# A recurrent stage built anew: convolution taps from PSUM, edges added apart, output products spread over two halves

### Which function is being tuned?

```python
h = x
h = h + 0.5 * swiglu_ffn(rmsnorm(h), w_in, w_out)        # FFN1, d_ff = 2816
u = rmsnorm(h)
y = u @ rg_w_in + rg_b_in                                # (S, 2048)
gate, xb = split(y); gate = gelu(gate, approximate=True)
xb = causal_depthwise_conv(xb, conv_w, conv_b)           # 4 taps along the sequence
g = sigmoid(block_diagonal(xb, gate_w) + gate_b)         # 4 blocks of 256 -> 512
gate_x, gate_a = split(g)
a = exp(8 * gate_a * log_sigmoid(lam))
b = sqrt(1 - a*a) * (gate_x * xb)
hh = associative_scan(a, b)                              # h_t = a_t h_(t-1) + b_t
h = h + (hh * gate) @ rg_w_out + rg_b_out
h = h + 0.5 * swiglu_ffn(rmsnorm(h), ...)                # FFN2
# then shared K/V, FFN, differential attention, FFN, final rmsnorm
```

### What was edited?

The convolution reads the PSUM bank in place of a buffer in SBUF. ACT writes the last tap with bias and weight (x1), and DVE adds the other three taps, each shifted, so that the first one to three columns of a block lack the columns of the block before. POOL works these edge terms out for four chunks at once (ed) and adds them to three columns (in ca). There are four cast buffers XCB in place of two, twelve HG buffers in place of eight, and eight buffers of squares in the norm after the stage's first two blocks. Steps of each half follow one list (SLOT), with second entry 1 or 2 for a half further on, and the output products of a block are issued four in each of two halves. The steps of half 0 (PRE) are placed inside the last part of FFN1. At the start, 28 and 8 matmuls of 384 columns whose result nobody reads are added (spin), the first loads wait for one another, and the order of the first products is another.

```diff
+        yield "spin", 28
         for st in norm1(0, 0):
             yield st
+        yield "spin", 8
         for st in n2(0, 0):
             yield st
-        for tb in range(1, NTB):
-            early = tb > 1
+        for m in first[:3]:
+            yield "up", 0, m, 0
+        for st in norm1(0, 1):
+            yield st
+        for st in n2(0, 1, 0, 4):
+            yield st
+        yield "up", 0, first[3], 0
+        for st in n2(0, 1, 4, 8):
+            yield st
+        for tb in range(2, NTB):
             yield "up", 0, first[0], tb - 1
-            if not early:
-                yield "up", 0, first[1], 0
             for c in range(4):
                 yield "sq", 0, tb, c
-            yield "up", 0, first[1 if early else 2], tb - 1
+            yield "up", 0, first[1], tb - 1
             for c in range(4):
                 yield "nm", 0, tb, c, 7
                 yield "sq", 0, tb, c + 4
             for c in range(4, KD):
                 yield "nm", 0, tb, c, 7
             yield "rt", 0, tb, 7
-            if early:
-                yield "up", 0, first[2], tb - 1
+            yield "up", 0, first[2], tb - 1
...
 
+POINTS = [(tb, kind, n) for tb in (1, 2, 3) for kind, n in [("b", 0)] + [("d", n) for n in range(KD)] + [("u", n) for n in range(1, 4)] if tb < 3 or kind != "u"]
+PRE = [(11, 'xm', 0, 0), (11, 'x1', 0, 0), (11, 'cv', 0, 0), (15, 'xm', 0, 1), (15, 'x1', 0, 1), (15, 'cv', 0, 1), (20, 'xm', 0, 2), (21, 'x1', 0, 2), (22, 'cv', 0, 2), (25, 'xm', 0, 3), (27, 'x1', 0, 3), (30, 'cv', 0, 3), (29, 'ca', 0, 0), (31, 'ca', 0, 1), (31, 'ca', 0, 2), (31, 'ca', 0, 3), (32, 'ed', 2), (32, 'xm', 1, 0), (32, 'gt', 0, 0), (31, 'xm', 1, 1), (32, 'gt', 0, 1)]
+
...
+    def pre(*at):
+        if s == 0 and at in POINTS:
+            for st in PRE:
+                if POINTS[min(st[0], len(POINTS) - 1)] == at:
+                    yield st[1:] + ((6,) if st[2] == 0 else (st[3],) if st[1] == "xm" else ()) if st[1] in ("xm", "x1", "cv") else st[1:]
+
...
+SLOT = [('gb', 0, 0), ('th', 0, 0), ('u', 0, 0), ('gb', 0, 1), ('u', 0, 1), ('cv', 1, 0), ('om', 0), ('ge', 0, 0), ('th', 0, 1), ('gt', 0, 2), ('x1', 1, 0), ('gt', 0, 3), ('oe', 0), ('ge', 0, 1), ('gb', 0, 2), ('x1', 1, 1), ('cv', 1, 1), ('om', 1), ('ca', 1, 0), ('gb', 0, 3), ('th', 0, 2), ('u', 0, 2), ('th', 0, 3), ('u', 0, 3), ('oe', 1), ('om', 2), ('xm', 1, 2), ('ge', 0, 2), ('ca', 1, 1), ('gt', 1, 1), ('oe', 2), ('om', 3), ('xm', 1, 3), ('ex', 0, 0), ('lm', 0, 0), ('ge', 0, 3), ('n2', 2), ('sc', 0, 0), ('x1', 1, 2), ('sc', 0, 1), ('gt', 1, 0), ('cv', 1, 2), ('hg', 0, 0), ('ex', 0, 1), ('oe', 3), ('hg', 0, 1), ('x1', 1, 3), ('cv', 1, 3), ('xm', 2, 0), ('ca', 1, 2), ('ca', 1, 3), ('ed', 3), ('lm', 0, 1), ('sq', 0), ('sq', 1), ('sq', 2), ('sq', 3), ('nm',), ('sc', 0, 2), ('sc', 0, 3), ('xm', 2, 1), ('hg', 0, 2), ('n2', 3), ('hg', 0, 3)]
...
-            yield "oe", tb, 7, 6
+        outs = [((i - 2) // 2, 4 * (i % 2) + n) for n in range(4)] if i > 1 else []
+        normal = i // 2 - 2
+        for t in SLOT:
+            what = t[0]
+            if what in ("om", "oe"):
+                if outs:
+                    yield (what,) + outs[t[1]] + (7,)
+            elif what == "n2":
+                for st in side[:t[1]]:
+                    yield st
+                side = side[t[1]:]
+            elif what == "sq":
+                if i >= 4:
+                    yield "sq", 2, normal, 4 * (i % 2) + t[1]
+            elif what == "nm":
+                if i >= 4 and i % 2:
+                    for c in range(KD):
+                        yield "nm", 2, normal, c, 7
+                    yield "rt", 2, normal, 7
+                    side += n2(2, normal)
+            elif i + t[1] < NHALF:
+                if what == "ed":
+                    yield "ed", i + t[1] + 1 if t[1] == 1 else i + t[1]
+                elif what in ("gb", "ge"):
+                    yield what, i, t[2], 6 + t[2] % 2 if i < 2 else t[2] % 2 if i == NHALF - 1 else 6
+                elif what in ("xm", "x1", "cv"):
+                    yield what, i + t[1], t[2], t[2] % 2
+                else:
+                    yield what, i + t[1], t[2]
         if i == 6:
             for m in FGROUPS[0]:
                 yield "win", 1, m
...
     yield "up", 1, 0, 0
     yield "up", 1, 1, 0
+    for st in side:
+        yield st
+    for st in norm1(2, 2):
+        yield st
     for mo in range(KD):
         yield "om", 3, mo, 4 + mo % 3
         yield "oe", 3, mo, 4 + mo % 3
...
 
 def build_program():
...
 
         R0 = region("R0", 65536)
         R1 = region("R1", 65536)
-        R2 = region("R2", 78 * 1024 + 64)
...
         XCR = [view(R2, o, F32, (NB,)) for o in (69632, 71680, 73728, 16384, 65536, 67584, 77888)]
-        XCB = [view(R2, o, BF16, (NB,)) for o in (0, 4096)]
+        XCB = [view(R2, o, BF16, (NB,)) for o in (0, 4096, 75776, 76800)]
         AB = [view(R2, o, F32, (NB,)) for o in (49152, 51200, 53248, 55296)]
         GL = [view(R2, o, F32, (NB,)) for o in (18432, 36864, 38912, 10240)]
         QB = [view(R2, o, F32, (NB,)) for o in (8192, 12288)]
-        HG = [view(R2, o, BF16, (NB,)) for o in (1024, 2048, 3072, 5120, 6144, 7168, 14336, 15360)]
...
+        HST = view(R2, 77824, F32, (8,))
+        SQ8 = SQ + [view(R2, o, BF16, (NB,)) for o in (84032, 85056, 86080, 87104)]
 
...
             return (i, c - 1) if c else (i - 1, 3)
 
+        def squares(k, tb):
+            return SQ5 if k == 5 else SQ8 if k == 2 and tb < 2 else SQ
+
+        def slot(i):
+            return 4 * (i % 3)
+
         def final_down(s, tb):
             return (s, LAST, KD - 1, tb)
...
+                if what == "spin":
+                    for n in range(st[1]):
+                        matmul(PS(6, 0, 384), ONESM, C16.rearrange("p a b -> p (a b)"), True, True)
+                elif what == "nm":
...
-                    fill(bank, hist_out, (i, c))
+                    fill(bank, conved, (i, c))
...
                     q.wait_ge(wrg_in, 0)
...
+                            ins = matmul(PS(bank), WRG[:, n, kk, lo:lo + 128], XCB[kk + (c & 2)], kk == 0, kk == 1)
                     ins.then_inc(*gates_ps.up((i, c)))
                 elif what == "om":
...
-                    q.wait_ge(hg_done, (2 * tb + 1, 3))
+                    q.wait_all(hg_done, [(2 * tb + h, c) for h in range(2) for c in range(4)])
                     fill(bank, added, ("r", tb, mo))
                     for kc in range(KD):
-                        ins = matmul(PS(bank), WRO[:, kc, mo * 128:(mo + 1) * 128], HG[kc], kc == 0, kc == KD - 1)
+                        ins = matmul(PS(bank), WRO[:, kc, mo * 128:(mo + 1) * 128], HG[slot(2 * tb + kc // 4) + kc % 4], kc == 0, kc == KD - 1)
...
                         q.wait_ge(x_in[4 if (tb, c // 4) == (0, 1) else tb], 0)
-                    if c >= 4:
+                    if len(sq) == 8:
+                        if tb:
+                            q.wait_ge(summed, (k, 0, c))
+                        elif c < 4:
+                            q.wait_ge(summed, (1, NTB - 1, c + 4))
+                    elif c >= 4:
                         q.wait_ge(summed, (k, tb, c - 4))
...
                     q.wait_ge(expd, 0)
-                    act(dv("tmp", 0, 8), dv("tmp", 0, 8), AF.Ln, bias=1.0).then_inc(*expd.up(1))
-                elif what == "xe":
+                    act(dv("cbias", 0, 8), dv("cbias", 0, 8), AF.Ln, bias=1.0).then_inc(*expd.up(1))
+                elif what == "x1":
                     _, i, c, bank = st
                     ch = 4 * (i % 2) + c
                     q.wait_ge(x_ps, (i, c))
-                    if (i, c) != (0, 0):
-                        q.wait_ge(conved, chunk_before(i, c))
-                    act(XB[:, 3:3 + NB], PS(bank), AF.Identity, bias=cv("rg_b_in", 8 + ch)).then_inc(*x_sb.up((i, c)))
                     if (i, c) == (0, 0):
                         q.wait_ge(setup, 0)
-                    q.wait_ge(hist_in, (i, c))
-                    act(dv("hist", 3 * ch, 3), PS(bank, NB - 3, NB), AF.Identity, bias=cv("rg_b_in", 8 + ch)).then_inc(*hist_out.up((i, c)))
+                    q.wait_ge(edged, i)
+                    act(HIST[:, :, ch], PS(bank, NB - 3, NB), AF.Copy).then_inc(*hist_out.up((i, c)))
+                    at = 4 * i + c
+                    if at == 3:
+                        q.wait_ge(down, (0, 2, KD - 1, NTB - 1))
+                    if at == 4:
+                        q.wait_ge(mixed, (0, NFF - 1, NTB - 1))
+                    if at >= 7:
+                        q.wait_ge(scanned, divmod(at - 7, 4))
+                    act(XCR[at % 7], PS(bank), AF.Identity, bias=dv("cbias", ch), scale=cv("rg_conv_w", 24 + ch)).then_inc(*tapped.up((i, c)))
                 elif what == "th":
                     _, i, c = st
...
+                    _, i, c, bank = st
                     ch = 4 * (i % 2) + c
-                    at = 4 * i + c
-                    xc = XCR[at % 7]
-                    if at == 3:
```

(108 more changed lines are left out.)

58 lines of the change are left out of this document (32 added, 26 removed).

### Where does the old version spend its time?

How to read it: one execution, slowest core, us unless ns; L and a number is a source line. 1 busy time by engine, 2 the same in 40 slices (tenths; PEclk the granted TensorE clock), 3 DMA queues, 4 the chain that set the end, 5 groups by cost and what they waited for, 6 DMA issues and landing times.

```text
span 2818.3 us, 34061 instructions; the slowest of 8 cores (2810.7 to 2818.3 us)
## 1 busy us (share of the span) xinstructions
PE 2607.9 (93%) x13589; PEld 1236.4 (44%) x13832; DVE 1388.0 (49%) x2333; ACT 971.9 (34%) x1826; POOL 303.8 (11%) x581
## 2 busy tenths in 40 slices
PE   4999999877879999999999999888888899999997
PEld 1444444323334444444444444455555544444443
DVE  2524434697855234447442345765664644442346
ACT  3210013577751110143101115276767763101124
POOL 0000000033320000000000000122112300000000
PEclk9999999989989999999999999999999999999999
DMA  6331243100023311401323023410112601213203
GB/s 166 49 47 25 38 70 51 30 1 0 1 45 49 56 23 30 75 1 26 53 42 53 15 56 95 114 38 20 35 25 45 165 1 24 48 34 53 36 11 120
DMA packets 63070, 131.50 MB, mean 47 GB/s; under 512 B 7616, under 2 KB 19264, under 8 KB 62784
## 3 DMA queue, kind: packets, MB, share of 16 engines
q0 software_dynamic: 32272, 84.95, 18.3%
q1 hardware_dynamic: 30640, 44.37, 4.9%
HBM read 189.05 MB, written 16.78 MB: 73 GB/s over the span
## 4 chain that ended last, share of the span: by engine, by line
PE 79%; DVE 10%; ACT 5%; issue 3%; DMA 1%; SPq 1%; POOL 0%; another core or an unknown queue 0%; DVEq 0%; ACTq 0%
PE ps L851 79%; DVE R L1170 5%; ACT R L1011 3%; DVE R L1173 3%; ACT L1011 1%; DMA R<-xT 1%; DVE R L1166 1%; SPq L1514 1%; DMA R<-R 0%; POOL R L1471 0%; DVE R L1167 0%; DVE R L1345 0%; DVE R L1274 0%; DVE EC L1373 0%
## 5 line engine op out<-in xcount | busy, mean ns | idle before, releaser
L851 PE MATMUL ps<-R 128*128 128x512 bf16 (+3 forms) x13232 | 2555.1, 351 | 130.3 <-DVE R L1173 32.1
L851 PEld LDWEIGHTS ps<-R 128*128 128x128 bf16 (+1 forms) x13472 | 1205.9, 98 | 1455.0 <-issue 113.5
L1011 ACT ACTIVATE R<-ps 128x512 bf16<-128x512 f32 (+6 forms) x1117 | 556.9, 543 | 1623.2 <-PE ps L851 1592.1
L1173 DVE TENSOR_TENSOR R<-R,ps 128x512 bf16<-128x512 f32 x352 | 242.0, 687 | 917.7 <-ACT R L1011 916.9
L1170 DVE SCALAR_TENSOR_TENSOR R<-ps,R 128x512 f32<-128x512 f32 (+1 forms) x680 | 460.9, 684 | 177.7 <-PE ps L851 167.2
L1170 DVE SCALAR_TENSOR_TENSOR R<-R,EC 128x512 bf16<-128x512 f32 (+3 forms) x488 | 300.3, 665 | 49.3 <-ACT R L1011 44.8
L1011 ACT ACTIVATE R<-R 128x512 bf16<-128x512 f32 (+2 forms) x357 | 205.0, 614 | 133.4 <-DVE R L1170 81.5
L1401 POOL DMA_DIRECT2D R<-ffn_w_in x88 | 47.0, 536 | 1394.3 <-PE ps L851 1389.1
L851 PE MATMUL ps<-R,EC 128*128 128x512 bf16 (+1 forms) x229 | 85.9, 413 | 71.3 <-ACT R L1011 68.8
L1173 DVE TENSOR_TENSOR R<-ps,R 128x512 f32<-128x512 f32 x160 | 103.5, 685 | 94.3 <-PE ps L851 83.5
L1471 POOL TENSOR_TENSOR R<-R,EC 128x128 bf16<-128x128 bf16 x256 | 106.0, 430 | 379.6 <-ACT R L1011 376.3
(11 more groups left out here) (29 smaller groups left out, 192.4 us busy)
## 6 DMA issues: line engine op xcount, KB each, us to landing
R<-ffn_w_in POOLq DMA_DIRECT2D x88, 512.0 KB, 5.4
R<-ffn_w_out POOLq DMA_DIRECT2D x88, 256.0 KB, 9.5
h_spill<-R SPq DMA_DIRECT2D x4, 2048.0 KB, 11.7
R<-R SPq DMA_DIRECT2D x256, 32.0 KB, 1.9
R<-h_spill SPq DMA_DIRECT2D x4, 2048.0 KB, 18.4
R<-xT SPq DMA_DIRECT2D x3, 2048.0 KB, 26.5
outT<-R SPq DMA_DIRECT2D x6, 1024.0 KB, 4.2
R<-rg_w_in POOLq DMA_DIRECT2D x2, 2048.0 KB, 26.2
```

Of the source, the lines that this page charges most:

```text
L851: return q.go(e.matmul(out, lhsT, rhs, start=first, stop=final, skip_group_check=shared))
L1011: return q.go(e.activation(out, in_, func, bias=bias, scale=scale))
L1173: return q.go(e.tensor_tensor(out, in0, in1, op))
```

### How long did it take before?

| | before |
|---|---|
| median of 3 runs, us | 2823.4 (2822.36 to 2932.29) |
| profiled execution, us | 2819.94 (span of the slowest core 2818.3) |
| busy over the span | PE 93%, PE weight loads 44%, DVE 49%, ACT 34%, POOL 11% |
| granted PE clock, mean | 0.979 |
| 0 to 40 us | PE busy 7.83 us |
| 560 to 800 us (recurrent stage) | PE busy 176.3 us of 240, DVE 195.4, ACT 174.3 |
| 880 to 1400 us (FFN2) | PE busy over 99% |

### Did it help?

The kernel now needs 1.3% less time.

| | before | after |
|---|---|---|
| median, us | 2822.88 | 2785.59 |
| ratio | | 0.9869, 95% interval [0.985, 0.9889] |
| spans of the eight cores, profiled run, us | 2810.7 to 2818.3 | 2776.7 to 2782.9 |
| granted PE clock, mean | 0.978 to 0.979 | 0.980 to 0.983 |

The account below looks back on a forecast made before the run. No engine was taken as full around the recurrent stage: PE, DVE and ACT trade waits, chained by the single convolution buffer. Gains of 24 + 5 + 9 = 38 us lead from 2823 to about 2783; predicted 2782 us, range 2755 to 2812.

Parts of the forecast that it names:

- Start: At the kernel's start, loads in turn bring PE's real work 10 to 12 us forward, some returned later; 9 us taken.
- the added matmuls only fill idle time: At the start, the spins were claimed only to fill idle time; no gain was assigned to them.
- Seven halves: In the recurrent stage, each half was to fall from 31 us to 28, for 24 us in all.
- the single convolution buffer and DVE's first tap: In the recurrent stage, the buffer chains each chunk (PE waits 16.1 us, DVE 25.9); dropping the tap saves DVE 17 us.
- output products spread over two halves: In the recurrent stage, four output products a half instead of bursts every second half even out three engines' loads; no separate size.
- The table loads: In each half, a Gelu between the exponential groups adds two table loads, about 20 us of ACT over eight halves.
- Half 0 in FFN1: Half 0 of the recurrent stage, finished inside FFN1, gives 4 to 6 us more.
- Taps from PSUM: On DVE, the other three convolution taps may fall from a mean of 888 ns to near 683, up to 18 us.

### Why was the prediction right, and which of its steps were not?

The forecast was 2782 us in a range of 2755 to 2812, and the kernel took 2785.6. The sum was 24 us from the halves, 5 from half 0 and 9 from the start, 38 in all; measured were 37.3. Its terms hold nearly in size, part of the reason behind the largest does not, and one term was missing.

**The main cause.** Two thirds of the gain, 24 us, come from the new order of steps and the new convolution together, and a third, 12 to 14 us, from the start. With the convolution from PSUM and the new start but the old order, the kernel took 2835.8 us (2824.0 in span on the cores without a stretch of low clock); with the new order it takes 2785.6 (2780.2). The order is worth 44 us there, and 20 of them only pay back what the convolution costs in the old order. The whole new order with the old convolution was not run, so whether the convolution adds anything to the 24 us is not shown.

**Start, forecast 9 us: right, a little small.** With the new start alone in the kernel before, 2808.2 us against 2822.1: 14 us, or 11.9 in span. Loads that wait for one another bring the last part of the first block of x at 16.4 us in place of 31.2, and real products start at 21.4 in place of 36.2. That the added matmuls only fill idle time was not tried by itself, and the clock rows do not settle it: the granted clock of the first 30 us reads 0.83 with them and 1.00 without, but without them only four matmuls ran there.

**Seven halves, forecast from 31 to 28 us each: the gain was right in size (32.9 to 29.6, 22.9 us in all), the reason only in part.** Both ends were too low, by 1.9 and 1.6 us, and the errors cancel in the difference, which is luck. The 31 comes from no figure of the trace; the 28 rests on about 25 us of ACT a half, which is 203.9 / 8 without the 20 us of table loads that the same paragraph adds, and 28.0 with them. The prediction gave two reasons: the single convolution buffer and DVE's first tap held the halves, and output products spread over two halves would even out the loads. The first does not hold by itself. The buffer and the tap went away in the kernel with the new convolution in the old order, and the taps fell from 888 to 748 ns there too, yet its seven halves took 232.4 us against 230.0 with the old convolution. Over those halves PE's waits for the history copy (8.3 us) and for POOL (5.8) went away, and its waits for DVE rose from 14.4 to 32.7 us, as a bank is now held through three taps.

The second reason holds, but only inside the new order. Putting the eight output products back into one half there made the seven halves 235.9 us in place of 207.5; spreading them in the old kernel changed nothing (230.4 against 230.0). A part of an order pays only where the rest no longer holds the pace.

**The table loads, forecast as 20 us of ACT against the change: the loads came, the price did not.** There are 18 more (79 against 61, 23 us of ACT). Putting the fourth Gelu of each half ahead of the exponentials took 16 loads away and made the kernel 9.7 us slower, 2795.3 us. What mattered was when ACT's input came and not how much ACT had to do: its waits for PE ahead of bank reads rose from 11.7 to 37.9 us over seven halves. An output product stands between the third and the fourth gate product in PE's list, so the fourth Gelu, placed first, waits 2.76 us and holds back the exponentials that the scans need: in the half looked at they start 5.45 us after the third Gelu in place of 2.00, and over seven halves DVE's waits for ACT ahead of the scans rise from 4.1 to 27.9 us. The Trainium skill, "ScalarE: Activation LUTs", section "Rules for kernel authors", says to group functions by table set and finish one set before switching; by that rule the order with fewer loads wins, and here the measurement decides against it. The same page, section "What ACT_TABLE_LOAD costs", puts a switch at 1283 ns for the load and about 1380 ns for a drain; in this trace the load starts 0.01 us after the Gelu ahead of it has ended, takes 1.28 us, and the exponential behind it starts 1.30 us after the load began, so only the first part shows.

**Half 0 in FFN1, forecast 4 to 6 us: right in kind, low in size.** The trace has the stage's first scan 7.2 us earlier, counted from FFN1's last waiting weight load. With half 0's steps put back where they were, and all else as after, the kernel has 10.5 us more in span, all ahead of the first scan. The prediction had not seen that the new convolution makes this step dearer when it stands in the old place, since four chunks then pass one after another through a bank held for 3 us each.

**Missing: 8 us at the end of the stage.** From the first scan of half 7 to the FFN2 weight load that waits for PE the kernel after takes 89.0 us, the one before 80.9. By the lists of steps the norm of block 1, which ran in half 5, now ends in half 7, and FFN2's first products stand ahead of the norm of block 2. With the new convolution in the old order this stretch took 80.9 us, so it comes from the order and not from the convolution; which of its steps makes it, no run isolated.

**Taps from PSUM, forecast to come near 683 ns from 888: measured 748.** Before, three taps took 2.33 us when no large POOL instruction ran and 4.45 when a POOL product ran beside them; from PSUM, three took 2.3 us whenever they ran. Two such groups of taps of the kernel before, DVE rows of core 2:

```profile
564.71 2.33 DVE L1170 SCALAR_TENSOR_TENSOR R<-R,EC 128x512 f32<-128x512 f32 x3
...
571.40 4.45 DVE L1170 SCALAR_TENSOR_TENSOR R<-R,EC 128x512 f32<-128x512 f32 x3
```

The Trainium skill, "SBUF — State Buffer", section "Who interferes with whom", says that a DVE instruction with two SBUF inputs contends with a GpSimd instruction that reads SBUF. The trace agrees: the taps, with one input in PSUM, no longer stretch, while the normalizing instructions, with two SBUF inputs, still average 818 ns over the stage, against 683 each where only small POOL sums ran beside them (three in 2.05 us). But the 33 us of DVE work that the convolution saves (three taps and the first one took 84.4 + 17.9 us over the stage, three from PSUM 69.6) gave the halves nothing in the old order.

### What carries over to other kernels?

When an operand moves from a staged copy to the PSUM bank itself, cost the bank: here each was held 3 us in place of 0.7, and the convolution from PSUM cost 20 us until the steps were ordered to suit. Before paying to regroup functions or spread products, ask which wait takes the place of what is removed: 16 table loads cost less than the wait for a product that comes later in PE's list, and spreading was worth nothing in one order and up to 28 us in another. Test such parts inside the final order as well as alone, since here their single effects (-12 for the start, +20, 0) do not add up to the whole (-36 in span).

### What did the runs show of the hardware that was not expected?

Pairs of neighbouring cores (0 and 1, 2 and 3, and so on) can be granted a lower TensorE clock together for a stretch, while another pair of the same die (cores 0 to 3 or 4 to 7) keeps the full one. With half 0 put back where it was, cores 2 and 3 had 0.81 over 820 to 900 us, where PE was busy all the time and they issued 151 and 154 matmuls in each 40 us, while cores 0 and 1 had 1.00 and issued 187. This is no mean over stretches at the two usual levels, 1.2 GHz (0.5) and 2.4 GHz (1.00): the clock reads 0.81 in every single microsecond from 860 to 866 us and in each 5 us from 900 to 930 us.

Cores 2 and 3 ended at 2824.4 and 2821.3 us, the other six at 2789.4 to 2791.0. Such stretches came in most executions of that kernel, in all of the one with spread outputs and the old convolution and of the one with the new convolution in the old order, in four of ten of those with bunched outputs, and in no undisturbed execution of the kernels before and after.

What starts it stays open. Ahead of the fall at 780 us PE had been busy 27.2 of 40 us on core 2 and 26.5 on core 4, whose clock recovered. In the kernel with spread outputs and the old convolution cores 0 and 1 had 0.80 to 0.85 from the start to 300 us, in FFN1, which that edit does not touch, so that the order of steps starts it is not shown. It cost a core between about 5 and 37 us, as much as the whole change brings, so a reordering is read core by core before it is called slower.
